# Norms taken by halves and latent attention rearranged in a two-layer transformer kernel

## What was changed

Each product stage that ends in an update of x now orders its last products so that the four banks end one after another, and the update is made half by half inside the following norm. ScalarE takes the roots (Sqrt, with the table asked for by a one-element instruction), VectorE the reciprocals. The RMS norms and the norm of the latents no longer scale the rows; the turn is a product with a diagonal matrix of the reciprocal roots. A layer norm's first tile is scaled on ScalarE. In latent attention the rotations run on GpSimd from tables that hold the gains, the projections up and the turns are interleaved, heads are issued in a deeper pipeline, barriers are gone, and the output projection's first loads are split among the heads. The loads for the later sparse-attention block are issued in pieces during the next feed-forward block.

```diff
...
+                if events is not None:
+                    y, z = nk - 2, nk - 1
+                    pe.wait_ge(a_lo_done, A0 + z + 5)
+                    for k, t, h in ((y, 0, 0), (y, 0, 1), (y, 1, 0), (z, 0, 0), (z, 0, 1), (y, 1, 1), (z, 1, 0), (z, 1, 1)):
+                        ins = part_products(k, t, h)
+                        if (k, t, h) == (y, 1, 1) or (k, t, h) == (z, 1, 1):
+                            ins.then_inc(a_used, 1)
+                        elif k == z:
+                            events[t, h] = (pe_done, done("pe", ins))
+                    events[1, 1] = (a_used, A0 + nk + 4)
...
         def out_proj(w, scale):
-            update_x(a_used, proj_rows(w, KC, D), scale)
-        def update_x(used, ready, scale, ready0=None):
+            events = {}
+            proj_rows(w, KC, D, events=events)
+            root_table()
+            update_later(events, scale)
+        pending = {}
+        def update_later(events, scale):
+            pending["scale"] = scale
+            pending["events"] = events
+            pending["wait"] = x_free[0]
+        def update_rows(t, h):
+            if (t, h) not in pending.get("events", ()):
+                return
+            cols = slice(h * HALF, h * HALF + HALF)
+            which, n = pending["events"].pop((t, h))
             @block.vector
             def _(dve):
-                if ready0:
-                    dve.wait_ge(pe_done, ready0)
-                else:
-                    dve.wait_ge(used, ready)
-                if x_free[0]:
-                    dve.wait_ge(pool_done, x_free[0])
-                for t in range(NT):
-                    if ready0 and t == 1:
-                        dve.wait_ge(used, ready)
-                    for h in range(2):
-                        cols = slice(h * HALF, h * HALF + HALF)
-                        ins = dve.scalar_tensor_tensor(x[:, t, cols], bank[2 * t + h][:, :], scale, x[:, t, cols],
-                                                       ALU.mult, ALU.add)
-                    x_ready[t] = done("dve", ins)
+                dve.wait_ge(which, n)
+                if pending["wait"]:
+                    dve.wait_ge(pool_done, pending["wait"])
+                    pending["wait"] = 0
+                x_ready[t, h] = done("dve", dve.scalar_tensor_tensor(x[:, t, cols], bank[2 * t + h][:, :], pending["scale"],
+                                                                     x[:, t, cols], ALU.mult, ALU.add))
+        def root_table():
+            @block.scalar
+            def _(act):
+                act.wait_ge(dve_done, eps_set[0])
+                act.activation(junk[:, :], eps[:, 0:1], ACT.Sqrt)
...
+                    if by is None:
+                        return pe.transpose(o, src(t, k), ident[:, :])
+                    return pe.matmul(o, src(t, k), by(t, k), start=True, stop=True)
...
+            def roots(t, total, bias, ready):
+                @block.scalar
+                def _(act):
+                    act.wait_ge(dve_done, ready)
+                    act.wait_ge(act_done, m["sq", t])
+                    m["root", t] = done("act", act.activation(rstd[:, t:t + 1], total, ACT.Sqrt, scale=1.0 / D, bias=bias))
+            def diagonal(t):
+                @block.vector
+                def _(dve):
+                    dve.wait_ge(act_done, m["root", t])
+                    V(dve, dve.reciprocal(rstd[:, t:t + 1], rstd[:, t:t + 1]))
+                    m["diag", t] = done("dve", dve.tensor_scalar(diag[:, t, :], ident[:, :], rstd[:, t:t + 1], None, ALU.mult))
+            if counts["xp"] == 0:
+                @block.vector
+                def _(dve):
+                    dve.wait_ge(p_loaded, 16 * (len(rows[0::2]) + 3))
+            update_rows(0, 0)
+            update_rows(0, 1)
+            squares(slice(0, D), 0, ssq[:, 0:1])
+            roots(0, ssq[:, 0:1], eps[:, 0:1], eps_set[0])
+            update_rows(1, 0)
+            squares(slice(0, HALF), 1, ssq[:, 1:2])
+            diagonal(0)
+            @block.vector
+            def _(dve):
+                dve.wait_ge(act_done, m["sq", 1])
+                m["base"] = done("dve", dve.tensor_scalar(shift[:, :], ssq[:, 1:2], 1.0 / D, RMS_EPS, ALU.mult, ALU.add))
+            update_rows(1, 1)
             @block.scalar
             def _(act):
-                for t in range(NT):
-                    if x_ready[t]:
-                        act.wait_ge(dve_done, x_ready[t])
-                    sq[t] = done("act", act.activation(xn[:, t, :], x[:, t, :], ACT.Square,
-                                                       accum_out=ssq[:, t:t + 1]))
-            @block.vector
-            def _(dve):
-                for t in range(NT):
-                    dve.wait_ge(act_done, sq[t])
-                    ms[t] = done("dve", dve.tensor_scalar(ssq[:, t:t + 1], ssq[:, t:t + 1], 1.0 / D, RMS_EPS,
-                                                          ALU.mult, ALU.add))
-            inverse_root(ms, rs)
-            @block.vector
-            def _(dve):
-                for t in range(NT):
-                    dve.wait_ge(pool_done, rs[t])
-                    xs[t] = done("dve", dve.tensor_scalar(xn[:, t, :], x[:, t, :], rstd[:, t:t + 1], None, ALU.mult))
+                act.wait_ge(dve_done, m["base"])
+            squares(slice(HALF, D), 1, ssq[:, 1:2])
+            roots(1, ssq[:, 1:2], shift[:, :], m["base"])
+            diagonal(1)
...
+            def statistics(t, h):
+                @block.vector
+                def _(dve):
+                    dve.wait_ge(dve_done, x_ready[t, h])
+                    m["stat", t] = done("dve", dve.bn_stats(stat[:, t, h, :], x[:, t, h * HALF:h * HALF + HALF]))
...
+                update_rows(0, h)
+                statistics(0, h)
+            spread(0)
+            update_rows(1, 0)
+            inverse(0)
             @block.vector
             def _(dve):
-                agg = [0, 0]
-                for t in range(NT):
-                    dve.wait_ge(dve_done, x_ready[t])
-                    for h in range(2):
-                        last_stat = done("dve", dve.bn_stats(stat[:, t, h, :], x[:, t, h * HALF:h * HALF + HALF]))
-                    dve.wait_ge(dve_done, last_stat)
-                    V(dve, dve.bn_aggr(mv[:, t, :], stat[:, t, :, :]))
-                    ms[t] = done("dve", dve.tensor_scalar(ssq[:, t:t + 1], mv[:, t, 1:2], LN_EPS / ALPHA ** 2, None,
-                                                          ALU.add))
-            inverse_root(ms, rs)
+                dve.wait_ge(dve_done, m["rstd", 0])
+                m["shift"] = done("dve", dve.tensor_scalar(shift[:, :], mv[:, 0, 0:1], rstd[:, 0:1], -1.0, ALU.mult, ALU.mult))
+            @block.scalar
+            def _(act):
+                act.wait_ge(dve_done, m["shift"])
+                for h in range(2):
+                    cols = slice(h * HALF, h * HALF + HALF)
+                    m["xn", 0, h] = (act_done, done("act", act.activation(xn[:, 0, cols], x[:, 0, cols], ACT.Identity,
+                                                                          scale=rstd[:, 0:1], bias=shift[:, :])))
+            statistics(1, 0)
+            update_rows(1, 1)
+            statistics(1, 1)
+            spread(1)
+            inverse(1)
...
+            def last_downs(pe):
+                i = FT // 2 - 2
+                down_ready(pe, i, 2)
+                for t, h in ((0, 0), (0, 1), (1, 0)):
+                    down_rows(pe, 2, t, h)
+                down_ready(pe, i + 1, 1)
+                for h in range(2):
+                    events[0, h] = (pe_done, done("pe", down_rows(pe, 3, 0, h, last=True)))
+                down_rows(pe, 2, 1, 1).then_inc(b_used, 1)
+                events[1, 0] = (pe_done, done("pe", down_rows(pe, 3, 1, 0, last=True)))
+                down_rows(pe, 3, 1, 1, last=True).then_inc(b_used, 1)
+                events[1, 1] = (b_used, B0 + FT + 2)
...
+            latent = {}
+            proj_rows(a["odd_w_in"][0], KC, 704, parts=((0, QR), (QR, 704)), events=latent, split=counts["xp"] - KC)
...
+            for t in range(NT):
+                for h, (n, c0) in enumerate(((QR, 0), (KVR, QR))):
+                    @block.scalar
+                    def _(act):
+                        act.wait_ge(*latent[t, h])
+                        m["ss", t] = m["ss", t, h] = done("act", act.activation(
+                            junk_sq[:, 2 * t + h, 0:n], bank[2 * t + h][:, 0:n], ACT.Square, accum_out=ss[:, 2 * t + h:2 * t + h + 1]))
+                    @block.vector
+                    def _(dve):
+                        dve.wait_ge(act_done, m["ss", t, h])
+                        m["cp", t, h] = done("dve", dve.tensor_copy(cp[:, t, c0:(QR, 704)[h]], bank[2 * t + h][:, 0:(QR, 320)[h]]))
+                @block.scalar
+                def _(act):
+                    act.wait_ge(act_done, m["ss", t])
+                    for h, n in enumerate((QR, KVR)):
```

(145 more changed lines are left out.)

376 lines of the change are left out of this document (201 added, 175 removed).

## What the kernel has to compute

```python
def _rmsnorm(x, gain, eps=NORM_EPS):
    y = xf * lax.rsqrt(jnp.mean(xf * xf, axis=-1, keepdims=True) + eps)
    return (y * gain.astype(jnp.float32)).astype(x.dtype)

def _layer_norm(x, g, b):
    mu = jnp.mean(xf, axis=-1, keepdims=True)
    xc = xf - mu
    var = jnp.mean(xc * xc, axis=-1, keepdims=True)
    return (xc * lax.rsqrt(var + LN_EPS) * g + b).astype(x.dtype)

def _mla_mixer(h, cos, sin, w_in, q_a_norm, kv_a_norm, w_q_up, w_kv_up, q_norm, k_norm, w_out):
    p = h @ w_in                                   # 1024 -> 384 + 256 + 64
    c_q, c_kv, k_pe = jnp.split(p, (Q_RANK, Q_RANK + KV_RANK), axis=-1)
    q = (_rmsnorm(c_q, q_a_norm) @ w_q_up).reshape(B, T, MLA_HEADS, QK_DIM)
    kv = (_rmsnorm(c_kv, kv_a_norm) @ w_kv_up).reshape(B, T, MLA_HEADS, NOPE_DIM + V_DIM)
    k_nope, v = kv[..., :NOPE_DIM], kv[..., NOPE_DIM:]
    k = jnp.concatenate([k_nope, jnp.broadcast_to(k_pe[:, :, None, :], ...)], axis=-1)
    q = _rmsnorm(q, q_norm); k = _rmsnorm(k, k_norm)
    q = jnp.concatenate([q[..., :NOPE_DIM], _rope(q[..., NOPE_DIM:], cos, sin)], axis=-1)
    k = jnp.concatenate([k[..., :NOPE_DIM], _rope(k[..., NOPE_DIM:], cos, sin)], axis=-1)
    o = _causal_attention(q, k, v)                 # 8 heads, 256 x 256
    return o.reshape(B, T, MLA_HEADS * V_DIM) @ w_out
```

## Baseline

| | before |
|---|---|
| median of three runs | 2312.1 us |
| profiled execution, its own time | 2318.39 us |
| its span | 2316.5 us |
| TensorE matmul (PE) busy | 2163.9 us, 93% |
| VectorE (DVE) busy | 1576.0 us, 68% |
| ScalarE (ACT) busy | 1088.1 us, 47% |
| GpSimd (POOL) busy | 183.3 us, 8% |
| chain that ended last, by engine | PE 82%, DVE 8%, ACT 5%, issue 2%, POOL 1%, DMA 1% |
| mean granted clock of TensorE | 0.969 |
| a load of ScalarE's function table (one, at L592) | 1.28 us |

### One profiled run, no edit

The page is one execution under the profiler, slowest core; times in us unless marked ns, Lnnn a source line. Parts: engine busy times, 40 slices in busy tenths (PEclk is TensorE's granted clock), DMA queues, the critical chain, the costliest instruction groups (busy, mean ns, idle before and its releaser), DMA issues.

```text
span 2316.5 us, 36400 instructions
## 1 busy us (share of the span) xinstructions
PE 2163.9 (93%) x12979; PEld 1838.2 (79%) x12979; DVE 1576.0 (68%) x2507; ACT 1088.1 (47%) x1575; POOL 183.3 (8%) x183
## 2 busy tenths in 40 slices
PE   7999989999999987899999998899999999879996
PEld 6887978788788774788888887678878879767885
DVE  6776773777777655677777666687778764477775
ACT  5554722555444364455444346655534435314441
POOL 1001060000000001000000020010001002041001
PEclk9999997999999987899999999999999999989998
DMA  7664520666566440866566643157647655415762
GB/s 221 189 189 136 146 66 10 193 185 188 163 189 185 121 128 25 256 192 187 155 201 190 172 124 99 61 154 211 187 145 212 190 145 153 138 41 164 215 185 68
DMA packets 474391, 357.92 MB, mean 155 GB/s; under 512 B 13580, under 2 KB 439976, under 8 KB 474312
## 3 DMA queue, kind: packets, MB, share of 16 engines
q1 hardware_dynamic: 470112, 344.83, 51.3%
q0 software_dynamic: 3728, 11.83, 1.6%
q10 hardware_dynamic: 472, 0.20, 0.0%
HBM read 355.73 MB, written 1.07 MB: 154 GB/s over the span
## 4 chain that ended last, share of the span: by engine, by line
PE 82%; DVE 8%; ACT 5%; issue 2%; POOL 1%; DMA 1%; PEldq 0%; POOLq 0%; DVEq 0%; PEld 0%; ACTq 0%
PE bank L812 29%; PE bank L844 21%; PE bank L814 14%; PE bank L467 5%; PE bank L421 5%; ACT arena L2521 2%; DVE lo_a L344 1%; DVE x_res L508 1%; PE bank L1019 1%; DMA raw_a<-in_ffn_w_up 1%; DVE stat L657 1%; PE bank L527 1%; ACT hi_a L338 0%; PE bank L2186 0%; PE bank L550 0%
## 5 line engine op out<-in xcount | busy, mean ns | idle before, releaser
L812 PE MATMUL bank<-act_split,hi_a 128*128 128x512 f32 x2816 | 1005.4, 399 | 4.9 <-DVE act_split L574 4.9
L814 PE MATMUL bank<-act_split,lo_a 128*128 128x256 f32 x2816 | 791.6, 281 | 0.0
L344 DVE TENSOR_TENSOR lo_a<-raw_a,hi_a 128x1024 fp32r<-128x1024 f32 x484 | 575.6, 1228 | 165.5 <-ACT hi_a L338 163.1
L812 PEld LDWEIGHTS bank<-act_split,hi_a 128*128 128x128 f32 x2816 | 531.1, 189 | 136.1 <-issue 7.0
L338 ACT ACTIVATE hi_a<-raw_a 128x1024 fp32r<-128x1024 f32 x484 | 499.7, 1057 | 150.0 <-PE bank L814 74.8
L814 PEld LDWEIGHTS bank<-act_split,lo_a 128*128 128x128 f32 x2816 | 533.7, 190 | 7.0 <-issue 0.7
L779 DVE TENSOR_REDUCE hf<-bank 128x256 f32<-128x512 f32 x176 | 121.7, 691 | 320.0 <-PE bank L814 320.0
L748 ACT ACTIVATE hi_b<-raw_b 128x1024 fp32r<-128x1024 f32 x176 | 186.7, 1061 | 227.8 <-PE bank L844 227.8
L844 PE MATMUL bank<-lo_b,h_hi 128*128 128x512 f32 x704 | 275.9, 392 | 0.0
L844 PE MATMUL bank<-hi_b,h_hi 128*128 128x512 f32 x704 | 275.8, 392 | 0.0
L844 PE MATMUL bank<-hi_b,h_lo 128*128 128x512 f32 x704 | 274.0, 389 | 0.0
(11 more groups left out here) (438 smaller groups left out, 2381.1 us busy)
## 6 DMA issues: line engine op xcount, KB each, us to landing
raw_a<-in_ffn_w_gate SPq DMA_DIRECT2D x176, 512.0 KB, 5.0
raw_a<-in_ffn_w_up SPq DMA_DIRECT2D x176, 512.0 KB, 6.1
raw_b<-in_ffn_w_down SPq DMA_DIRECT2D x176, 512.0 KB, 3.7
raw_a<-in_hgrn_w_in SPq DMA_DIRECT2D x32, 512.0 KB, 4.4
raw_a<-in_even_w_in SPq DMA_DIRECT2D x24, 512.0 KB, 4.8
raw_a<-in_nsa_w_in SPq DMA_DIRECT2D x16, 512.0 KB, 4.7
raw_a<-in_even_w_out SPq DMA_DIRECT2D x8, 512.0 KB, 4.0
raw_a<-in_odd_w_out SPq DMA_DIRECT2D x8, 512.0 KB, 4.6
```

Source lines behind the costliest of these rows:

```text
L344: dve.tensor_tensor(lo_a[:, slot, :], raw_a[:, slot, :], hi_a[:, slot, :].bitcast(F32), ALU.subtract).then_inc(a_lo_done, 1)
L812: pe.matmul(parts[:, :].rearrange("p (m t) -> p m t", m=2), hi_a[:, n % 4, w], act_split[:, :, k, :], start=(k == 0), stop=False)
L814: return pe.matmul(parts[:, 0:T], lo_a[:, n % 4, w], act_hi[:, k, :], start=False, stop=(k == KC - 1))
```

## Expected

TensorE, 93 per cent busy, was taken as the bound, with gains only where a product stage waits for a norm. 13 + 24 + 27 - 4 = 60 us off 2312 gave 2252; 2254 us was taken, range 2232 to 2285.

## On the chip

The edit saved 1.5% of the run time.

The kernel after the change takes 2277.8 us, the median of four runs (2272.3 to 2282.4); the kernel before, four runs, 2313.5 us. The ratio is 0.9845, with a 95% interval of 0.9815 to 0.9874: 36 us or 1.5% faster. The profiled execution took 2273.9 us, its span is 2272.2 us, 44.3 us under that of before, so the single profiles flatter the change by about 8 us: the profiled execution of before was 5 us slower than its median, that of after 4 us faster.

The account below looks back on a forecast made before the run.

Parts of the forecast that it names:

- the 4 us charged: Whole kernel: charge for table loads that stick out at the norms and for the products with diagonal matrices, 4 us in all.
- latent attention gives 27 us: Latent attention: shorter latent norm chain, 15 us before the first score, 4 from deeper head pipeline, about 4 from barriers and loads.
- dropped barriers and spread loads give 4 us: Around latent attention: no barriers, and spread loads that no longer make a feed-forward load land late; about 4 of the 27 us.
- an RMS norm falls from 7.0 to 4.5 us, 13 us in all: RMS norms between feed-forward blocks: half-wise updates and squares, unscaled x save 2.5 us, six times, the first worth less.
- a layer norm gives 4 us, 24 us in all: Layer norms: 6.6 us from update to last transposes falls to some 2.5 by halves, 4 us saved six times.
- table loads cost little: ScalarE at each norm: root's and SiLU's table loads, 1.28 us each, the first under down products, the second before a slack SiLU.
- The rival named for the other side: Table loads in every norm's chain (31 us) and slow GpSimd rotations (some 40 us) give about 2325 us; slower: chance 0.03.

## Review

### Why the time fell by 36 us and not by 60

2254 us was forecast, with a range of 2232 to 2285; 2277.8 was measured. The direction and the range held, the sum of 60 us did not.

**The main cause.** The norms and the spread loads brought the gain. With the norms alone changed the kernel took 2298.4 us against 2315.0 of before, ratio 0.992 (0.990 to 0.995); with the loads for the sparse attention spread as well 2279.2 us, ratio 0.986 (0.983 to 0.988); with the new latent attention too 2277.8 us, ratio 0.985. So in ratios the norms gave about 18 us, the spread loads about 16, and the inner rearrangement of latent attention about 2, which the intervals do not tell from nothing. How the first two share is not sharp: the runs with the norms alone spread over 14 us, and between the profiled spans the three parts are 28.5, 10.3 and 5.5 us of 44.3.

**Where the 60 us went.** In the terms of the forecast, and by the two profiles: the layer norms gave 20.9 us of 24; the RMS norms about 4 of 13 (an estimate, see below); latent attention with barriers and loads about 16 of 27 (its stretch shrank by 18.1, with two RMS norms in it); small gains elsewhere, 1.3 us in the eight feed-forward blocks and 0.7 at a turn of x, stand against the 4 us charged. That makes 43 of the 44.3; the medians give 36. The range held with 7 us to spare at its upper end.

**Step: latent attention gives 27 us.** This failed, and in its make-up above all. The stretch between the feed-forward blocks around it shrank by 18.1 us, but with the old attention in the new kernel it shrank by 13.8 already; and with the attention of the kernel after left as it is, it took 135.1 to 143.9 us in four profiles. Its pieces:
- From the upward projections to the first score 15 us were expected; 11.5 came (49.8 to 38.3 us). With the old attention in the new kernel it stayed at 49.8. This mechanism was right: the old chain of rotations and sums on VectorE is gone from it.
- The norm of the latents was to fall from 9.3 to 5 us; it took 10.3. A sine of the position angles and a table load of 1.28 us stand before its squares in ScalarE's order.
- The heads were to gain 4 us by a deeper pipeline and lost 5.5. At full clock one head takes about 3.05 us in both orders, so the deeper pipeline gained nothing there. In the kernel after the granted clock was 0.50 from 866.4 to 886.9, the heads' first 20 us; in the kernel before it was 0.50 from 891.3 to 905.0, and with the old attention under the new norms 1.00 throughout the heads. The new heads took 32.2, 39.2 and 44.3 us at granted clocks of 0.98, 0.72 and 0.62. Splits of weights put among the heads make TensorE wait 4.6 us where the clock is full. What was won before the first score was mostly given back there. That the new order brings the low clock is not shown: the same order once ran at 0.98. What the engine did before such a fall, with the old attention: the granted clock was 0.51 from 866 to 880, where TensorE turned and waited (5.3 of 14 us busy), and 1.00 in the 30 us before and behind. The Trainium skill, "TensorE: Matmul & The Clock Gate", Part 4 on the transpose, says that transposes do not count as work for the gate the way matmuls do; this trace agrees in so far as the fall came in that stretch, and does not tell the turns from the waits.
- Outside these three terms, 7.8 us were won ahead of the end of the first projection. The norm there fell from 9.6 to 5.7 us, 3.0 of it without the barrier (8.7 us with the old attention and its barrier), and the projection from 19.7 to 15.9, mostly since the kernel before ran 6.8 us of it at a granted clock of 0.50.

**Step: dropped barriers and spread loads give 4 us.** The mechanism was right, the size too small. The barrier is in the 3.0 us just named. From the output projection to the next feed-forward block 35.4 us passed before the change and 30.2 after it, 28.1 with the old attention. With the new norms and the loads put back early it was 38.9: a load of the next block was waited for during 18.5 us, and because VectorE splits it before it updates x, the norm waited too, and the granted clock fell to 0.50. So the early loads cost the new norms 10.8 us here. Against the kernel before, dropped barriers and spread loads gave 3.0 and 5.2 us in the profiles, with the 0.9 us of one RMS norm in the latter. The kernel before already had such a DMA wait on its chain, 16.1 us long; that was the number to take seriously.

**Step: an RMS norm falls from 7.0 to 4.5 us, 13 us in all.** It fell to 6.1, and for its size this is the term furthest off. The one behind the convolution mixer gave 2.2 us and the plain ones 0.9 each, but the first of all lost 1.8, as its ten products with diagonal matrices took 4.6 us where ten turns had taken 2.3. With 0.9 for each of the two around latent attention, an estimate for what is not barrier or load there, this is about 4 us. The removed work is removed, but the update of the last half starts 1.03 us late behind other work of VectorE, so that the second tile's diagonal matrix is ready only 3.4 us after the last product; 2.7 more pass to the next product. TensorE, held by fills and by the first tile's products, comes free at the same time within 0.1 us. With the late update moved forward the norm took 6.00 us, with plain turns and scaled rows as well 6.54 us; neither run took both paths away, and none took out the fills. The forecast was made from the last half's chain alone, as if every engine were free for it.

**Step: a layer norm gives 4 us, 24 us in all.** The total nearly held, 20.9 us, but only in part for the reason given; that it came so near is luck. Three of the six gave 2.1 us (9.7 to 7.6 us between two feed-forward blocks): the chain behind the last update is 2.7 us, near the 2.5 foreseen, but the update starts 1.7 us after its product, since four updates and four statistics, 1.3 us a half, are more than the last products can cover. The other three made up for it: the two behind a mixer gave 5.0 and 4.7 us, as the update no longer comes in one piece of 2.5 us after the last product, and as the kernel before ran 3.4 us of each at a granted clock of 0.50; the last one gave 4.9 with the end of the kernel.

**Step: table loads cost little.** This held, for more loads than foreseen: 160 of the 185 are inside the feed-forward loops, where the forecast had two a norm; the kernel before had 80 there. Without 152 of them the blocks kept their 184.9 to 185.4 us. The rival named for the other side (31 us of loads, 40 us of slow rotations) did not occur.

### What to carry to other kernels

Add up each engine's whole queue around a norm, not the last item's chain: what is split into halves must still pass through one engine in order. A bulk load issued "off the path" just ahead of a stage change can cost more than the norm itself (10.8 us here, for a norm of 6.1); pace it by the progress of the block that hides it. And when TensorE reaches a stage sooner through a stretch in which it mostly waits, look at the granted clock of the stage behind it before counting the gain.

### What the runs showed of the hardware

- A table load took 1.283 us each time. The Trainium skill, "ScalarE: Activation LUTs", What ACT_TABLE_LOAD costs, gives the same 1283 ns and adds a drain of about 1380 ns. The trace shows no such drain: in the kernel after the sine ended at 820.35, the load ran from 820.37 to 821.65 and the next activation began at 821.66. The measurement decides: 1.3 us here.
- Entering a feed-forward loop with the square root's table made two table loads in every round, one before a plain copy and one before the SiLU (80 and 80 in the eight blocks); entering it with the SiLU's table made none. The kernel before had the same two in four of its eight blocks (40 and 40).
- A product of a 128x128 block with a diagonal matrix in fp32 is two instructions and about 0.24 us at full clock (32 instructions in 3.93 us), a transpose is one and about 0.14 us (8 in 1.11 us).
- One and the same head code took 32.2 to 44.3 us in three executions, at granted clocks from 0.98 to 0.62. A single profile of such a kernel does not rank two versions by its whole span, and a stretch only where the granted clock is the same.
- Not explained: six of the eight feed-forward blocks are 0.3 to 0.5 us longer than before, with the table loads and without them, while the first and the fourth are 1.6 and 2.0 us shorter.
